# Expert stage: the next tile's x is transposed together with the second half of h, between the second and third slice of the last product

**Profile.** The page is one execution under the profiler, slowest core; times in us unless marked ns, Lnnn a source line. Parts: engine busy times, 40 slices in busy tenths (PEclk is TensorE's granted clock), DMA queues, the critical chain, the costliest instruction groups (busy, mean ns, idle before and its releaser), DMA issues. The chain is left out here.

```text
span 2797.6 us, 42799 instructions
## 1 busy us (share of the span) xinstructions
PE 2576.8 (92%) x13455; PEld 2181.4 (78%) x13456; DVE 1622.0 (58%) x3059; ACT 1206.8 (43%) x2065; POOL 496.4 (18%) x538
## 2 busy tenths in 40 slices
PE   6999997899999999979699999769999999999990
PEld 5788886788888888879688888558888888888870
DVE  6323332666666666649544444569575577557846
ACT  4111111445444454437311110249575577557856
POOL 0111111101001010025323333112121122112210
PEclk9999998899999999979899999879999999999995
DMA  6354434756565564369434443359798788779946
GB/s 224 119 169 134 147 131 135 232 191 209 174 194 181 188 207 160 119 147 244 165 113 135 135 135 128 135 212 363 247 318 301 240 271 312 250 237 324 379 133 263
DMA packets 261731, 566.40 MB, mean 202 GB/s; under 512 B 27024, under 2 KB 119952, under 8 KB 259584
## 3 DMA queue, kind: packets, MB, share of 16 engines
q1 hardware_dynamic: 170192, 430.50, 45.2%
q0 software_dynamic: 18720, 64.96, 9.1%
q10 hardware_dynamic: 72720, 69.68, 7.5%
HBM read 433.45 MB, written 131.60 MB: 202 GB/s over the span
## 5 line engine op out<-in xcount | busy, mean ns | idle before, releaser
L2293 DVE TENSOR_TENSOR e_wl<-rw_raw,e_wh 128x1024 fp32r<-128x1024 f32 (+1 forms) x384 | 448.1, 1219 | 27.3 <-ACT e_wh L2231 26.6
L2231 ACT ACTIVATE e_wh<-rw_raw 128x1024 fp32r<-128x1024 f32 (+1 forms) x384 | 377.0, 1049 | 6.4 <-PEq L76 6.4
L2181 PE MATMUL e_p_gu<-e_wh,e_xh 128*128 128x512 f32 (+1 forms) x784 | 310.4, 396 | 1.5 <-DVE e_xl L2298 1.5
L2183 PE MATMUL e_p_gu<-e_wl,e_xh 128*128 128x512 f32 (+1 forms) x784 | 306.2, 391 | 0.0
L2182 PE MATMUL e_p_gu<-e_wh,e_xl 128*128 128x512 f32 (+1 forms) x784 | 305.6, 390 | 0.0
L246 PE MATMUL j_pg<-qkv_w_hi,j_xh 128*128 128x512 f32 (+1 forms) x640 | 243.3, 380 | 10.1 <-DVE qkv_w_lo L416 10.1
L248 PE MATMUL j_pg<-qkv_w_lo,j_xh 128*128 128x512 f32 (+1 forms) x640 | 237.7, 371 | 0.0
L247 PE MATMUL j_pg<-qkv_w_hi,j_xl 128*128 128x512 f32 (+1 forms) x640 | 236.9, 370 | 0.0
L1136 PE MATMUL b_pg<-b_g_wh,b_g_xh 128*128 128x512 f32 x512 | 208.1, 407 | 0.7 <-DVE b_g_out L1323 0.7
L1193 ACT ACTIVATE b_th<-b_t 128x512 fp32r<-128x512 f32 (+3 forms) x160 | 85.4, 534 | 285.2 <-PE b_t L1121 276.4
L1136 PE MATMUL b_pg<-b_g_wl,b_g_xh 128*128 128x512 f32 x512 | 204.6, 400 | 0.0
(11 more groups left out here) (344 smaller groups left out, 5913.6 us busy)
## 6 DMA issues: line engine op xcount, KB each, us to landing
rw_raw<-w_gate_up SPq DMA_DIRECT2D x256, 512.0 KB, 6.8
rw_raw<-w_down SPq DMA_DIRECT2D x128, 512.0 KB
b_g_xh<-xt_hi SPq DMA_DIRECT2D x64, 512.0 KB, 4.0
b_g_xl<-xt_lo SPq DMA_DIRECT2D x64, 512.0 KB, 5.0
gates<-b_g_out ACTq DMA_DIRECT2D x64, 256.0 KB
m_gt<-gates SPq DMA_DIRECT2D x16, 1024.0 KB
qk_hi<-j_staged ACTq DMA_DIRECT2D x16, 832.0 KB, 4.5
qk_lo<-j_staged ACTq DMA_DIRECT2D x16, 832.0 KB, 6.9
```

Source lines behind the costliest of these rows:

```text
L2181: nc.tensor.matmul(p_gu[p][:], xh[:, at], hi, start=(k == 0), stop=False)
L2183: last = nc.tensor.matmul(p_gu[p][:], xh[:, at], lo, start=False, stop=(k == KD - 1))
L2231: nc.scalar.activation(wh[:, slot(e, s), :], raw[:, s:s + 1, :], ACT.Copy).then_inc(w_hi, 1)
L2293: nc.vector.tensor_tensor(wl[:, slot(e, s), :], raw[:, s:s + 1, :], f(wh[:, slot(e, s), :]), ALU.subtract).then_inc(w_lo, 1)
```

**Timings so far.**

| what | value |
|---|---|
| median time | 2803.34 us |
| profiled execution | 2799.3 us, span 2797.6 us |
| TensorE busy over the span | 2576.8 us (92%) |
| 1900 to 2700 us: TensorE busy, granted clock | all 800 us, 1.00 |
| 1900 to 2100 us: ScalarE / VectorE busy | 146.29 / 146.23 us |
| start of the x transposes of two tiles in a row | 2309.89 and 2327.63 us |
| matmuls of the gate product, line L2181 | 784, that is 16 for each of 49 tiles |
| table loads of ScalarE from 1880 to 2720 us | 30 |

**Reference program.**

```python
def hierarchical_moe(x, w_group, b_group, w_router, b_router, w_gate_up, w_down):
    ...
    order = jnp.argsort(eid)
    tok = order // TOP_K
    sizes = jnp.bincount(eid, length=N_EXPERTS).astype(jnp.int32)
    xs = xt[tok]
    hgu = lax.ragged_dot(xs, w_gate_up, sizes)
    g, u = jnp.split(hgu, 2, axis=-1)
    ys = lax.ragged_dot(jax.nn.silu(g) * u, w_down, sizes)
    ys = ys * wts.reshape(-1)[order][:, None].astype(ys.dtype)
    out = jnp.zeros((t, dm), ys.dtype).at[tok].add(ys)
    return out.reshape(b, s, dm)
```

**Patch.** In TensorE's list the eight transposes of the next tile's x stood ahead of the first down slice, and the two transposes of the second half of h stood between the first and the second slice. Now both stand between the second and the third slice, h first and x behind it. ScalarE copies the second half of h ahead of x, where it was behind x. VectorE makes the low part of h ahead of that of x too, and the last early weight slice comes ahead of both.

```diff
@@ TensorE
                     for p in range(PIECES):
                         gate_and_up(g, e, p)
 
+                    pe.wait_ge(y_out, g + 1)
+                    down(g, e, 0)
+                    down(g, e, 1)
+                    turn_h(g, 1)
                     pe.wait_ge(gathered, 16 * (g + 2))
                     turn_x(g + 1, 0)
                     turn_x(g + 1, 1)
-
-                    pe.wait_ge(y_out, g + 1)
-                    down(g, e, 0)
-                    turn_h(g, 1)
-                    down(g, e, 1)
                     down(g, e, 2)
                     down(g, e, 3).then_inc(down_done, 1)
@@ ScalarE
                 silu(1)
+                high_h(1)
                 high_x(g + 1, 0)
                 high_x(g + 1, 1)
-                high_h(1)
@@ VectorE
                 multiply(1)
+                early(3)
+                low_h(1)
                 low_x(g + 1, 0)
                 low_x(g + 1, 1)
-                low_h(1)
-                early(3)
```

**After the run.** Change in run time: +1.9%.

The changed kernel takes 2852.65 us (median, 2847.12 to 2859.15); the kernel before, timed beside it, 2799.99 us. The ratio is 1.0189, with a 95% interval of 1.0169 to 1.0208: slower by about 53 us, or 48 us by the spans of the two profiled executions (2845.4 against 2797.6 us). Inside the expert stage the two traces differ by 51.6 us: from the first to the last transposes of h it is 855.7 us before (1864.8 to 2720.5) and 907.3 us after (1861.4 to 2768.7). The number of table loads in the stage (30) and of gate products (784) is as before, so the 49 tiles are the same.

What follows compares the result with a forecast made beforehand. The prediction took TensorE as the bound in the expert stage, one tile every 17.74 us. Its sum: 30 x 1.3 = 39, plus 19 x 0.3 = 6, less 1, so 44 us, to 2847 us, range 2826 to 2866.

Steps and rivals of the forecast that it cites:

- a wait of 1.3 us before the first down slice of 30 experts: TensorE, first tiles with both neighbours' weight copies: first half of h 1.36 us later, wanted 0.79 earlier, margin 0.95; 39 us.
- a wait of 0.3 us before the third slice of every other tile: TensorE: ten transposes, about 1.1 us, no longer cover the low half of h, 1.26 us; 19 tiles, 6 us.
- 1.09 - 0.24 = 0.85: ScalarE's list: x copies (1.09 us) now behind the second half of h, less the 0.24 us pause before the result.
- of which 0.1 was counted: TensorE, first down slice: the start after a wait, taking the forecast wait from 1.2 to about 1.3 us.
- The 1 us of saved switches: TensorE: at most one switch between transposes and products saved per tile, 1 us over 49 tiles.
- The price of 0.02 us per switch: TensorE: a switch is worth some 0.02 us, taken from the x run's 0.79 us for eight transposes.
- The rival: Low h in time for the third slice, ScalarE's later weight copies absorbed: 2802 us; within 0.2% was given 0.06.

**Why the prediction was right.**

The prediction was 2847 us with a range of 2826 to 2866; measured were 2852.65 us, ratio 1.0189 (1.0169 to 1.0208) to the kernel before. It had named two costs: a wait of 1.3 us before the first down slice of 30 experts, because ScalarE comes back too late to h, and a wait of 0.3 us before the third slice of every other tile. Both were found.

**The main cause: a loop through ScalarE became longer than TensorE's own work.** In an expert's first tile, the first down slice needs the low first half of h. ScalarE reaches that half only behind a fixed list: second half of h of the tile before, four weight copies, the result, four more copies, a table load, silu, three copies. The loop is the time from an expert's first slice to the next expert's first slice along this list, if nothing else had to be waited for. If it is shorter than TensorE's own step it costs nothing.

Before, ScalarE copied x ahead of the list, in the gap while TensorE made the first slice. The rows of the kernel before, ScalarE and then VectorE (the first slice starts at 2062.34):

```profile
2064.22 0.38 ACT L2244 ACTIVATE e_hh<-e_phh 128x256 fp32r<-128x256 f32 x1 [0.95 <-PE e_phh L2165]
...
2078.12 0.39 ACT L2244 ACTIVATE e_hh<-e_phh 128x256 fp32r<-128x256 f32 x1
...
2078.72 0.42 DVE L2307 TENSOR_TENSOR e_hl<-e_phh,e_hh 128x256 fp32r<-128x256 f32 x1
```

The loop was 1.88 us to the second half of h, 13.66 us of list (13.90 with a pause of 0.24), 1.02 us to the low part and about 0.23 us to the product, 16.8 us. That is less than TensorE's step of 17.74 us. The change puts a second slice ahead of the second half of h (3.27 us in place of 1.88) and the x copies into the list behind it (14.53 us of list). The loop is now 19.18 us, and TensorE waits for it: its step grows by 1.44 us in each of about 30 experts, 43 us.

The runs bear this out. With ScalarE's copies of three of twelve slices cut short and nothing else, the kernel took 2822.16 us, 30 us less than the changed one, and the loop as worked out gives 30 x (1.44 - 0.38) = 32, as the third slice's wait then counts in these tiles too. With VectorE's part of the same slices cut short it took 2846.28 us and the step stayed at 19.21 us. With the second half of h back at its old place on TensorE, and only x moved there, it took 2844.16 us and the step of these tiles was 19.20 us: ScalarE's weight copies start 4.7 us after the first slice there as in the changed kernel, where it was 2.16 us before. So the move of x on TensorE, with the new order of ScalarE's and VectorE's lists, is enough for the main cost.

The prediction missed one piece of the path. The low first half of h starts when VectorE has done two subtractions of early weight slices (2.36 us, the first of them 0.38 us late because of ScalarE's copy), 0.37 us after ScalarE has handed that half over. ScalarE's lateness sets the loop, but its last link is VectorE's.

The Trainium skill, "TensorE: Matmul & The Clock Gate", section "Architectural detail: the array is 16× 32×32, not 1× 128×128", says that ScalarE and VectorE run their queues strictly first in, first out. The trace agrees: ScalarE idles 3.07 us ahead of the second half of h, and none of the next expert's weight copies, which stand behind it in the list, goes ahead.

**The second cost: the cover of the low second half of h.** The prediction said that ten transposes of about 1.1 us no longer cover the 1.26 us from a transpose to the low part, about 0.3 us a tile. It measured 0.38 us: the third slice starts 1.17 us after the x transposes do, where 0.79 would do. The ten transposes cover 0.23 + 0.79 = 1.02 us, not 1.1, and the product starts 0.13 us after the low part. In the 30 tiles on the loop this wait is inside the 19.18 us, as the prediction had it: with x alone moved on TensorE the wait is gone and those tiles still take 19.20 us. It counts in the other 19, 7 us; in the changed kernel they take 18.1 us a step. With only the second half of h moved and no x transposes as cover, the same path costs 1.2 to 1.3 us in every tile, and the kernel took 2861.73 us.

**Sizes.** 30 x 1.44 + 19 x 0.38 = 50 us, against the 44 us forecast; measured are 48 us by the two profiled spans, 51.6 us inside their expert stages and 53 us by the medians. The terms that were sized low are the delay per expert (1.3 forecast, 1.44 measured) and the third slice's wait (0.3 forecast, 0.38 measured). The first holds errors that partly cancel. The second half of h came 3.27 us after the first slice, where 2.8 for the two slices and 0.4 from the transposes to the copy, 3.2, was forecast. The list grows by 0.63 us (13.90 to 14.53) and not by 1.09 - 0.24 = 0.85: besides the lost pause, the result follows the four copies before it 0.11 us closer and the first half of h its three copies 0.14 us closer (2.84 us after they start, 2.98 before). Why they do no run shows. From the first half of h to its low part it is 1.15 us and not 1.02, because of VectorE's two subtractions, and from there to the product 0.23, of which 0.1 was counted. That is +0.07, -0.22, +0.13 and +0.13, 0.11 of the 0.14 us.

**The gain.** The 1 us of saved switches can't be seen. The price of 0.02 us per switch does not follow from the 0.79 us of the x run. Two transposes of h delay what follows by 0.22 to 0.23 us when they stand alone (0.13 to 0.14 us to the next product, which then takes 0.09 us longer to its successor) and by 0.23 us at the head of the x run. No run of this study shows a saving from one run of ten.

**The other side.** The rival was that ScalarE's later copies are absorbed. With only ScalarE's and VectorE's lists reordered and TensorE's as before they are: 2804.07 us, ratio 1.0012 (0.9995 to 1.0030), with a loop of 17.65 us against a step of 17.74. It is the move of x on TensorE that goes past it: that on top gave 2844.16 us. The later second half of h on top of the reordered lists, with x left ahead of the first slice, was not run.

**What to carry to other kernels.**

Where engines run fixed lists, add up the closed loop through the helper engine (from a product to the transpose it releases, through the helper's list, back to the product that needs it) and compare it with the busiest engine's step; here a reorder was free while the loop (17.65 us) stayed below that step (17.74), and at 19.18 us the busiest engine waited for the rest. Copies that filled a helper's gap turn into critical work when they move behind the event it waits for. A transpose whose copy is needed soon wants independent products between it and its user: here the copies took 1.26 us, which one slice of six products (1.4 us) covered and ten transposes (1.02 us) did not.

**What the runs showed that I had not expected.**

- Small waits of a helper add up. VectorE of the changed kernel looked limited by its own subtractions, back to back but for four gaps of 0.15 to 0.38 us; with ScalarE's copies of three slices cut short the gaps closed together and VectorE's stretch became 1.02 us shorter, where I expected 0.45.
- The first down product starts 0.23 to 0.24 us after the low half that it waited for (2069.50 to 2069.73; 2088.68 to 2088.92), with its weight load at 2069.72, only 0.01 us ahead. Before the third slice it is 0.13 us (2073.84 to 2073.97). Why the two differ no run shows. In the running stream the load starts about 0.23 us ahead of its product and is hidden.
- TensorE's granted clock stayed at 1.00 (the 2.4 GHz level) from 1900 to 2700 us with 28 of 800 us idle in pieces of 1 us and less, so the waits cost only their own length.
